# RMS norms at the stage edges in halves and by chunks, one joint norm between two blocks, raw transposes for the router

## The diff under test

- **First, up and layer-1 norms.** The row sums come in parts (halves of 512, or sums carried over as the bias of the root), the mean and epsilon are folded into the square and the root, scaling goes by halves, and each 128-column chunk of the turned result has a bank and a semaphore step of its own. The first two weight pieces are multiplied chunk by chunk (`first_piece`). At the start and at layer 1 the first three pieces are split inside the norm (`ahead`).
- **Start.** `x` and the first slab are loaded in two parts each, `ident` and `pv` come through ScalarE's queue, the load of `rg` waits for the norm.
- **Between the blocks.** One set of sums (of x*x and of x*x*g*g) gives both norms; GpSimd makes the scaled `X` later. Layer 0's first pieces are split before the edge; buffers 6 to 8 are dropped six pieces before the end of the down projection.
- **Router.** The unscaled `X` is transposed, half of it during the output projection; the scale is applied in the softmax's exponential, in `XH` on ScalarE and in `XNe` on GpSimd. A write of ones moves to GpSimd, and `pick` is marked by halves.
- **End.** The last gain is loaded earlier, and the halves are finished one after the other.

```diff
-    drop = {first["fq", 0]: (3, 4, 5), N1: (6, 7, 8), ...
-    buf, buf_prev, split_at = buffer_plan(len(pieces), lend, drop, (N1, N1 + NL, N1 + 2 * NL))
+    drop = {first["fq", 0]: (3, 4, 5), N1 - 6: (6, 7, 8), ...
+    buf, buf_prev, split_at = buffer_plan(len(pieces), lend, drop, (N1 + NL, N1 + 2 * NL))
...
 TensorE
-        def norm(tag, split):
-            rstd(tag)
-            for pr in range(4):
-                    ... 4 transposes into bk[pr] ...
-                t.then_inc(*pe_s.mark(("tr", tag, pr)))
+        def norm(tag):
+            ...
+            for c in range(8):
+                bank_free(c)
+                for tb in range(2):
+                    P.wait_ge(*(dve_s if tb else act_s)["xn", tag, c // 4])
+                    t = e.transpose(bk[c][:, tb * 128:tb * 128 + 128], XNs[tag][:, tb, c * 128:(c + 1) * 128], ident[:, :])
+                t.then_inc(*pe_s.mark(("tr", tag, c)))
+        def raw_turn(l, c):
+            ...
+                P.wait_ge(*dve_s["po", l, c // 4, tb])
+                t = e.transpose(bk[b][:, tb * 128:tb * 128 + 128], X[:, tb, c * 128:(c + 1) * 128], ident[:, :])
+        def first_piece(p, b, j, tag):
+            P.wait_ge(*act_h[p])
+            for k in range(4):
+                P.wait_ge(*act_s["hh", tag, kk])
+                ... 2 matmuls wh x HT.h ...
+                P.wait_ge(*dve_l[p])
+                ... 2 matmuls wl x HT.h ...
+                P.wait_ge(*dve_s["ht", tag, kk])
+                ... 2 matmuls wh x HT.l ...
+                    if l != "f" and i == 1 and j == 2:      # in project
+                        for c in range(4):
+                            raw_turn(l, c)
 ScalarE
-        def norm(tag, H):
-            rstd(tag, XN)
-            A.wait_ge(*dve_s["rs", tag])
-            e.activation(XN[:, 0, :], X[:, 0, :], ACT.Copy, scale=c_rs[:, 4:5]).then_inc(*act_s.mark(("xn", tag)))
+        def norm(tag, ahead=()):
+            for h in range(2):
+                e.activation(XN[:, 0, s], X[:, 0, s], ACT.Copy, scale=c_rs[:, 4:5]).then_inc(*act_s.mark(("xn", tag, h)))
+            for p in ahead[0:1]:
+                high(p)
+            for c in range(8):
+                A.wait_ge(*pe_s["tr", tag, c])
+                e.activation(HT.h[:, c, :], bk[c][:, 0:256], ACT.Copy, scale=par(gain, c)).then_inc(*act_s.mark(("hh", tag, c)))
+                if c == 3: ... high(ahead[1]) ...; then high(ahead[2])
...
-                t = e.activation(L2[:, tb, :], L2[:, tb, :], ACT.Exp, bias=c_nm[:, tb:tb + 1], accum_out=...)
+                t = e.activation(L2[:, tb, :], bk[7][:, 16 * tb:16 * tb + 16], ACT.Exp, bias=c_nm[:, tb:tb + 1],
+                                 scale=c_rs[:, 4 + tb:5 + tb], accum_out=...)
 VectorE
+        def weighted_square(tb):
+            e.tensor_tensor_reduce(out=XSQ[:, tb, :], in0=XSQ[:, tb, :], in1=FG2, ..., accum_out=c_ss[:, 4 + tb:5 + tb])
-        final_norm("ffn_end", FGs["ffn"], s_fg["fg"], "ffn")
+        weighted_square(0)
+        ...
+        weighted_square(1)
 GpSimd
+        G.wait_ge(*dve_s["rs", "first", 1])
         e.dma_start(RGf, I["rg"])
+            e.tensor_scalar(X[:, tb, :], X[:, tb, :], c_rs[:, 6 + tb:7 + tb], None, ALU.mult)   # after layer 0's norm
+            e.tensor_tensor(X[:, tb, :], X[:, tb, :], FG, ALU.mult)
...
+                e.tensor_scalar(XNe[:, tb, :], X[:, tb, :], c_rs[:, 4 + tb:5 + tb], None, ALU.mult)  # router edge
+                e.tensor_tensor(XL[:, tb, :], XNe[:, tb, :], XH[:, tb, :].bitcast(F32), ALU.subtract)
-        for s, v in stage("end", "PE", "DVE", "ACT"):
-            G.wait_ge(s, v)
-        e.dma_start(FGs["end"], I["norm_final"]...)
+        e.dma_start(FGe, I["norm_final"]...)
 SyncE
-        e.dma_start(X, I["x"]...); ident; pv
+        for tb in range(2):
+            e.dma_start(X[:, tb, :], ...)
+        ... slab 0 in two halves of 1 MB ...
```

More of the change, by code:

```diff
@@ L343, in build @@
     c_wm = sm[:, 500:501]
+    c_eps = sm[:, 504:505]
     c_tmp = sm[:, 512:640]
@@ L437, in build, with flat, rest_bias @@
     bank_f, bank_l = fill_banks(sched_f, 0), fill_banks(sched_l, 4)
[L439 to L463, removed]
+    GAIN = {"first": "g1", "ffn": "g2", "m0": "gm0", "m1": "gm1"}
+    ADDED = {"m0": "f", "m1": 0, "end": 1}
+    def flat(ap):
+        return ap.rearrange("p a b -> p (a b)")
+    def rest_bias(tag, tb):
+        return c_eps if tag == "first" or tb == 0 and tag in ("m1", "end") else c_ss[:, tb:tb + 1]
     def tensor_program(e):
@@ L504, in mm3 @@
             return e.matmul(o, wl, xh, start=False, stop=stop, skip_group_check=True)
+        def first_piece(p, b, j, tag):
+            wh, wl = (x[:, 0:1024].rearrange("p (a b) -> p a b", a=4) for x in wb[buf[p]])
+            P.wait_ge(*act_h[p])
+            bank_free(b)
+            for k in range(4):
+                kk = 4 * j + k
+                P.wait_ge(*act_s["hh", tag, kk])
+                for c in range(2):
+                    e.matmul(bk[b][:, c * 256:(c + 1) * 256], wh[:, k, c * 128:(c + 1) * 128], HT.h[:, kk, :],
+                             start=(j == 0 and k == 0 and c == 0), stop=False, skip_group_check=True)
+                P.wait_ge(*dve_l[p])
+                for c in range(2):
+                    e.matmul(bk[b][:, c * 256:(c + 1) * 256], wl[:, k, c * 128:(c + 1) * 128], HT.h[:, kk, :],
+                             start=False, stop=False, skip_group_check=True)
+                P.wait_ge(*dve_s["ht", tag, kk])
+                for c in range(2):
+                    t = e.matmul(bk[b][:, c * 256:(c + 1) * 256], wh[:, k, c * 128:(c + 1) * 128], HT.l[:, kk, :],
+                                 start=False, stop=(j == 1 and k == 3 and c == 1), skip_group_check=True)
+            t.then_inc(*pe_w.mark(p))
         def halves(p, a, b):
@@ L726, in tensor_program @@
         reached("wout", "PE")
-        norm("ffn", True)
+        norm("ffn")
         reached("ffn", "PE")
@@ L879, in tensor_program @@
             for k in range(8):
-                j, pr = k % 4, k // 2
-                P.wait_ge(*(act_s if pr % 2 else dve_s)["ht", f"e{l}", pr])
+                j = k % 4
+                if k == 4:
+                    for c in range(4, 8):
+                        raw_turn(l, c)
+                P.wait_ge(*(dve_s if k % 2 else act_s)["ht", l, k])
                 t = e.matmul(bk[4][32 * j:32 * j + 32, 0:256], RW[:, k, :], HTf[:, k, :], start=(k < 4), stop=(k >= 4))
@@ L897, in tensor_program @@
             reader[5] = [(dve_s, ("aft", l))]
-            keep([(dve_s, ("top", l, r)) for r in range(4)] + [(dve_s, ("top", l, "all")), (dve_s, ("mask", l))], 2, 1)
+            keep([(dve_s, ("top", l, r)) for r in range(4)] + [(dve_s, ("top", l, "all")), (dve_s, ("mask", l)), (dve_s, ("count", l))], 4, 0)
             P.wait_ge(*dve_s["rank", l])
@@ L978, in tensor_program, with low @@
             for b in range(4, 8):
-                reader[b] = [(dve_s, ("ab", l, (b - 4) // 2))]
+                reader[b] = [(dve_s, ("ab", l, b - 4))]
         reached("end", "PE")
-        rstd("end")
     def vector_program(e):
         V = Eng(e)
+        early = set()
+        def low(p):
+            n, view, _ = pieces[p]
+            src = view(slot_ap[slot[n]])
+            a, b = src.shape[1], src.shape[2]
+            hi, lo = (x[:, 0:a * b].rearrange("p (a b) -> p a b", a=a) for x in wb[buf[p]])
+            V.wait_ge(*act_h[p])
+            e.tensor_tensor(lo, src, hi.bitcast(F32), ALU.subtract).then_inc(*dve_l.mark(p))
@@ L1009, in norm @@
-        def norm(tag, H):
-            gain, XN = norm_sets(tag)
-            rstd(tag, XN)
[L1012 to L1020, removed]
-                            t = e.tensor_scalar(HTf[:, c, :], ps, par(gain, c), None, ALU.mult)
-                    else:
-                        V.wait_ge(*act_s["hh", tag, pr])
-                        t = e.scalar_tensor_tensor(H.l[:, c, :], ps, par(gain, c), H.hf[:, c, :], ALU.mult, ALU.subtract)
-                if H is not HTf or pr % 2 == 0:
-                    t.then_inc(*dve_s.mark(("ht", tag, pr)))
+                if p not in early:
+                    low(p)
@@ new lines, in square, with inverse @@
+        def square(out_, in_, init, accum, step):
+            e.tensor_tensor_reduce(out=out_, in0=in_, in1=in_, scale=1.0 / 1024, scalar=init, op0=ALU.mult,
+                                   op1=ALU.add, accum_out=accum).then_inc(*dve_s.mark(step))
+        def inverse(tag, tb):
+            V.wait_ge(*act_s["rt", tag, tb])
+            e.reciprocal(c_rs[:, 4 + tb:5 + tb], c_rs[:, 2 + tb:3 + tb]).then_inc(*dve_s.mark(("rs", tag, tb)))
+        def norm(tag, ahead=()):
+            early.update(ahead)
+            gain, XN = GAIN[tag], XNs[tag]
+            inverse(tag, 0)
+            inverse(tag, 1)
+            V.wait_ge(*dve_s["rs", tag, 1])
+            for h in range(2):
+                s = slice(512 * h, 512 * h + 512)
```

(145 more changed lines are left out.)

277 lines of the change are left out of this document (154 added, 123 removed).

## The computation

```python
def rmsnorm(x, g):
    return x * lax.rsqrt(jnp.mean(x * x, axis=-1, keepdims=True) + 1e-6) * g
# first block
h = rmsnorm(x, norm1_g); proj = h @ w_in            # recurrent branch, two attentions, gates
x = x + m @ w_out
h = rmsnorm(x, norm2_g); u = causal_dwconv(h @ ffn_up)
x = x + (gelu(u_gate) * u_val) @ ffn_down
x = rmsnorm(x, final_g)                              # end of the first block
# second block, two layers
for l in range(2):
    h = h + hybrid_mixer(rmsnorm(h, norm_mix[l]), ...)   # projections, attention, gates, w_out
    y = rmsnorm(h, norm_ffn[l])
    aff = softmax(y @ w_router[l]); gate, idx = top_k(aff.T, 32)      # 16 experts
    ye = (silu(y[idx] @ w_gate) * (y[idx] @ w_up)) @ w_down           # 12 MB of weights an expert
    h = h.at[idx].add(gate * ye)
return rmsnorm(h, norm_final)
```

## Where the time went without the edit

| what | us |
|---|---|
| median of 3 runs (lowest to highest) | 1980.64 (1977.32 to 1985.21) |
| profiled execution, its own time | 1976.7 |
| its span | 1974.8 |
| TensorE busy / VectorE / ScalarE | 1609.9 / 727.9 / 635.9 |
| weight slabs, share of the DMA queue | 68.5% |

### Profiler output for the unedited kernel

How to read it: one execution, slowest core, us unless ns; L and a number is a source line. 1 busy time by engine, 2 the same in 40 slices (tenths; PEclk the granted TensorE clock), 3 DMA queues, 4 the chain that set the end, 5 groups by cost and what they waited for, 6 DMA issues and landing times.

```text
span 1974.8 us, 31774 instructions
## 1 busy us (share of the span) xinstructions
PE 1609.9 (82%) x14228; PEld 1260.9 (64%) x14228; DVE 727.9 (37%) x1388; ACT 635.9 (32%) x1149; POOL 66.6 (3%) x88
## 2 busy tenths in 40 slices
PE   6989989999998999877656766799998866657665
PEld 6978988999788888543333333688896533333333
DVE  5685556887454656300000000436665000000001
ACT  5745534665354654210000000445743100000001
POOL 0030000000001100100000000001001000000000
PEclk9999989999999999898889788999999988888888
DMA  6433335554454339699999999644366999999996
GB/s 253 172 139 129 129 128 210 196 199 175 158 181 155 133 114 399 265 429 430 429 430 431 431 430 430 279 168 160 124 257 287 422 430 430 430 429 430 430 431 270
DMA packets 47608, 570.44 MB, mean 289 GB/s; under 512 B 8976, under 2 KB 9504, under 8 KB 13424
## 3 DMA queue, kind: packets, MB, share of 16 engines
q1 hardware_dynamic: 39008, 552.86, 68.5%
q0 software_dynamic: 4512, 14.44, 2.1%
q10 hardware_dynamic: 3952, 1.12, 0.2%
HBM read 566.28 MB, written 2.10 MB: 288 GB/s over the span
## 4 chain that ended last, share of the span: by engine, by line
PE 48%; DMA 36%; DVE 9%; ACT 5%; issue 1%; POOL 0%; DVEq 0%; SPq 0%; ACTq 0%; POOLq 0%
DMA slab<-in_slabs 35%; PE bank L502 11%; PE bank L503 11%; PE bank L504 11%; PE bank L934 3%; PE bank L963 3%; DVE wl L993 2%; PE bank L973 2%; ACT wh L1535 1%; ACT sx L1783 1%; DVE sx L1195 1%; PE bank L778 1%; PE bank L831 1%; PE bank L801 1%; PE bank L764 1%
## 5 line engine op out<-in xcount | busy, mean ns | idle before, releaser
L502 PE MATMUL bank<-hth,wh 128*128 128x256 f32 x1408 | 410.3, 291 | 23.3 <-DVE wl L993 15.0
L993 DVE TENSOR_TENSOR wl<-slab,wh 128x1024 fp32r<-128x1024 f32 (+1 forms) x286 | 340.3, 1205 | 209.7 <-ACT wh L1535 209.3
L934 PE MATMUL bank<-slab,xe 128*32 128x256 f32 x4096 | 279.2, 423 | 161.4 <-DMA slab<-in_slabs 161.3
L503 PE MATMUL bank<-htl,wh 128*128 128x256 f32 x1408 | 402.0, 286 | 0.0
L504 PE MATMUL bank<-hth,wl 128*128 128x256 f32 x1408 | 401.8, 285 | 0.0
L1535 ACT ACTIVATE wh<-slab 128x1024 fp32r<-128x1024 f32 (+1 forms) x286 | 294.4, 1045 | 144.4 <-PE bank L504 140.6
L934 PEld LDWEIGHTS bank<-slab,xe 128*32 128x32 f32 x4096 | 132.8, 119 | 297.9 <-DMA slab<-in_slabs 199.8
L502 PEld LDWEIGHTS bank<-hth,wh 128*128 128x128 f32 x1408 | 273.7, 194 | 38.4 <-issue 22.4
L503 PEld LDWEIGHTS bank<-htl,wh 128*128 128x128 f32 x1408 | 273.9, 195 | 0.1
L504 PEld LDWEIGHTS bank<-hth,wl 128*128 128x128 f32 x1408 | 273.7, 194 | 0.0
L963 PE MATMUL bank<-slab,ha 128*32 128x256 f32 x2048 | 169.7, 494 | 82.6 <-ACT gz L1888 63.0
(11 more groups left out here) (322 smaller groups left out, 2038.7 us busy)
## 6 DMA issues: line engine op xcount, KB each, us to landing
slab<-in_slabs SPq DMA_DIRECT2D x260, 2048.0 KB, 38.6
bias<-in_bias POOLq DMA_DIRECT2D x56, 192.0 KB, 4.0
slab<-in_slabs SPq DMA_DIRECT2D x5, 1024.0 KB, 5.0
x<-in_x SPq DMA_DIRECT2D x1, 1024.0 KB, 6.5
rg<-in_rg POOLq DMA_DIRECT2D x1, 1024.0 KB, 9.2
scratch<-rel POOLq DMA_DIRECT2D x4, 256.0 KB, 3.0
out<-x SPq DMA_DIRECT2D x2, 512.0 KB, 2.6
bt<-scratch POOLq DMA_DIRECT2D x1, 768.0 KB, 4.8
```

The lines of the kernel that those rows point to most:

```text
L502: e.matmul(o, wh, xh, start=start, stop=False, skip_group_check=True)
L503: e.matmul(o, wh, xl, start=False, stop=False, skip_group_check=True)
L934: t = e.matmul(bk[bank][32 * j:32 * j + 32, 0:256], XE[:, c, 32 * ex:32 * ex + 32], w[:, k, 256 * j:256 * j + 256], start=(i == 0 and k == ...
L993: e.tensor_tensor(lo, src, hi.bitcast(F32), ALU.subtract).then_inc(*dve_l.mark(p))
```

## Forecast, written ahead of the run

The prediction took the edges as bound by a chain through all engines, first block and attention by TensorE with its splits, experts by DMA at 426 GB/s. Edge gains of 44 us, less 4, gave 1940 us, range 1930 to 1953.

## Timing with the edit

The kernel now needs 1.2% less time.

| | median | lowest to highest |
|---|---|---|
| before | 1981.36 us (4 runs) | 1977.32 to 1985.21 |
| changed | 1958.53 us (4 runs) | 1955.42 to 1959.14 |

The ratio is 0.9882, with a 95% interval of 0.9859 to 0.9904: 22.8 us faster, where 40 had been forecast (1940 us, range 1930 to 1953). The profiled executions differ by 17.8 us of span (1974.8 and 1957.0); the profiled one of before was 4.7 us faster than the median of before.

What follows compares the result with a forecast made beforehand.

Steps and rivals of the forecast that it cites:

- about 10 us less, and 2 more: Between the blocks: one of two norms, scalings and the split before the first matmul go; 2 us from shorter half clock.
- 5 us were forecast for each: Router edges: no wait for squares, root and scaling (about 4 us), ones and picks 0.5 to 1; 10 us for both.
- The strongest way to the other side: GpSimd's router-edge work holds the gather, dropped buffers stall last down pieces; all gains but the start's given back, 1982 us.
- Start and up projection: Start: first matmul near 12.5 instead of 21.17, about 9 us less; up projection: half a square, no mean scaling, 4 less.
- Layer 1: Layer 1 edge: shorter sums, early splits and chunks, 5 us less.
- the end: End of the kernel: no 2.66 us wait for the gain, half a square and half a scaling, 4 us less.
- Gains ahead of the experts: Time won ahead of the experts should stay won, as slabs stop in the router edge until an expert frees slots.
- The deduction of 4 us: Taken off the 44 us sum for chunk pacing, GpSimd's longer work beside VectorE, and raw turns inside the output projection.

## Looking back

### Why the prediction was wrong in size and right in direction

The changed kernel was forecast at 1940 us, 40 us faster, and took 1958.53, 22.8 us faster.

- **Main cause: a wait on GpSimd that the forecast did not see.** Between the blocks 12 us were forecast from one norm instead of two, an early split and less half clock. The norm did shrink: the first product came 9.6 us after the additions began, where it had been 16.8. But the change moved the scaling of `X` to GpSimd (four passes, 533.8 to 544.3 us), ahead of GpSimd's mark for layer 0, and every first use of three weight buffers waits for that mark. ScalarE made no split for 10.62 us, TensorE stood for 6.22 us and then ran at half clock, and the stretch gained 0.9 us. TensorE's half clock did not get shorter either (0.50 from about 547 to 552 us, and from 549 to 554 before). With the buffers and the mark moved so that splits no longer wait for these passes, the kernel took 1950.03 us, and the stretch became 55.3 us instead of 64.2: 9.8 us better than before the change, of the 12 forecast. The failed step is "about 10 us less, and 2 more" between the blocks; GpSimd's work was counted as a small cost beside VectorE, and never followed to the marks that it delays.
- **Second cause: GpSimd in the router edges.** 5 us were forecast for each, 4 of them because the router no longer waits for squares and scaling; 2.0 came in layer 0 and 0.3 in layer 1. The early part came: the exponential began 4.8 us after the last projection matmul instead of 9.3. But GpSimd had 5.68 us of scaling added ahead of its subtraction, which so ended at 791.7, when VectorE was ready for the counting scan at 789.5. The scan took 2.72 us instead of 0.68. With GpSimd's scaling left out (so that the low half of the gathered tokens is wrong), it took 0.68 us again, both router stretches became 2.7 us shorter, and the kernel took 1951.38 us. Of these 2.7 us, 1.4 came ahead of the gather and 1.3 from a gather at full clock. That clock is not shown to come from this edit: with the scaling kept, the gather ran at half clock in both layers of the changed kernel, and at full clock in one of the two layers in each of two other runs; with it left out, it ran at full clock in all six cases. In layer 1 the gather had been at full clock before the change, so that 1.6 us of the missing gain there are clock. Ahead of the gather the forecast also left out the identity matmuls that the change adds: the counted tile waited 0.7 us for TensorE (0.06 before the change), and 1.6 us once the scan was short. No run took these out, so their price is not shown. The Trainium skill, page "SBUF — State Buffer", section "Who interferes with whom", states that a VectorE instruction with two SBUF inputs contends with a GpSimd instruction that reads SBUF, for ports under an exclusive lock. The trace agrees: the scan, which has two inputs, ended at 792.2, 0.5 us after GpSimd. In the unchanged kernel a mask operation with one input was slow beside GpSimd (1.18 us, ending at 802.6 with GpSimd at 802.5, against 0.49 after the change), and the prediction read that kernel's edge without it.
- **The strongest way to the other side was half right.** It had GpSimd's work at the router edges hold the gather, and the dropped buffers stall the down projection, to 1982 us. GpSimd did hold the edge, through the scan (2.04 us longer) and not the gather, and not by all of the gain. The buffers cost nothing that the trace shows: TensorE was busy without a gap from 470 to 523 us, through the last pieces of the down projection.
- **Start and up projection: right mechanism, too large.** 9 and 4 us were forecast and 7.1 and 2.8 came. The first product began at 15.3 us, not near 12.5, because identity matmuls stood ahead of the transposes until 13.8. They are not a loss: with these and the ones at three other norms left out the kernel took 1961.38 us. At the start the transposes then began 3.7 us sooner but took 3.65 us instead of 1.91, and at the up projection the granted clock was 0.50 and the stretch 2.0 us longer. Start, up projection, the edge between the blocks and that of layer 1 together gained nothing; 3 us of that run lie among the experts and are not explained. The forecast had put the chunks' start at the end of the norm chain and had not counted what TensorE does in that gap.
- **Attention of layer 0: 1.5 us lost where nothing was forecast.** The granted clock fell to 0.51 for about 3 us in a place where it had stayed at 1.00 before, with the same instructions. Why is open.
- **Layer 1 held (4.4 us for 5), and the end nearly.** The end gave about 3.8 us between the first addition after the experts and the last instruction (1961.20 to 1974.8 before, 1947.16 to 1957.0 after), but the stretch with the last experts only 1.8.
- **Gains ahead of the experts did stay.** The slabs still stopped in the router edge (DMA share 0.53 over 27 us). With the wait on GpSimd gone, the 8.9 us that the stretch between the blocks gave back came out as 8.5 us of the kernel's time.
- **The deduction of 4 us** for pacing, GpSimd and raw transposes was far too small: the kernel with both GpSimd effects removed took 1943.87 us, 14.7 us less than the changed one. That is most of the 18.5 us between forecast and result, though some of it is the clock of the gathers (1.3 us in each layer), and a correct kernel has to do the scaling somewhere.

After the idle 6.22 us between the blocks the granted clock fell to 0.50, the lower level of 1.2 GHz, until about 552. Then, with TensorE busy, it was 1.00 again. The Trainium skill, page "TensorE: Matmul & The Clock Gate", section "What's actually happening", states that the throttled state is the default and that activity releases it; the traces agree, also in the run without identity matmuls (0.50 at the up projection, after TensorE had been idle for 2.66 us).

### What to carry to other kernels

When work moves to an engine that looks free, follow every mark that this engine raises after it: a stage mark that all engines must reach turns a pass "off the path" into a stop for whoever waits for the stage. Put the mark where the stage's memory is really free, and not where the program text begins the stage. And look at what VectorE does, to the microsecond, while GpSimd works: the scan beside it took four times as long. A GpSimd pass is better placed in a stretch in which VectorE waits for others.

### What was not expected of the hardware

- Beside GpSimd, VectorE's scan of 16x256 took 2.72 us instead of 0.68, and its 128x1024 subtraction 2.02 us instead of 1.23; GpSimd's 128x1024 scaling took 4.88 us instead of 2.85 in the same stretch. VectorE's MAX8 and MATCH_REPLACE8 took 0.42 and 0.40 us beside it, the same as alone.
- Twelve identity products (24 records) took 4.94 us at the start, on the path to the transposes. With them left out, the transposes began 3.7 us sooner and took 3.65 us instead of 1.91, and 0.9 us was left a hundred us later.
- In the router edge of layer 1 the gather ran at half clock after the change and at full clock before (5.5 us and 3.9 us from its first product to the first expert product). The same program can do either: before the change layer 0 took 5.5 us at half clock, and with the wait between the blocks removed, and the router edge untouched, layer 1 took 4.2 us at full clock. The number of identity matmuls ahead (48 records against 24) does not decide it, as these cases show. Why is open.
